# A decoder trunk on one core: the first four attention heads are transposed undivided, with row sums from PE

**Trace summary.** How to read it: one execution, slowest core, us unless ns; L and a number is a source line. 1 busy time by engine, 2 the same in 40 slices (tenths; PEclk the granted TensorE clock), 3 DMA queues, 4 the chain that set the end, 5 groups by cost and what they waited for, 6 DMA issues and landing times.

```text
span 1966.7 us, 23704 instructions
## 1 busy us (share of the span) xinstructions
PE 1943.1 (99%) x9192; PEld 1618.4 (82%) x9192; DVE 1464.6 (74%) x1858; ACT 891.1 (45%) x1244; POOL 219.7 (11%) x163
## 2 busy tenths in 40 slices
PE   8999999999999999999999999999999999999998
PEld 7788888888888888888888888888897898888886
DVE  7999953886767859999843999983369769989722
ACT  5554632352524435545621554562168435554510
POOL 0000011100000031000021000002145440000121
PEclk9999999999999999999999999999999999999999
DMA  4233132331313320422232242223222014222331
GB/s 172 86 120 138 48 115 76 143 134 43 134 43 134 113 102 2 152 104 86 89 102 79 99 155 98 86 89 103 83 90 82 1 55 160 86 86 101 103 99 62
DMA packets 76189, 189.53 MB, mean 96 GB/s; under 512 B 4144, under 2 KB 12336, under 8 KB 73008
## 3 DMA queue, kind: packets, MB, share of 16 engines
q1 hardware_dynamic: 76080, 188.04, 27.4%
HBM read 185.92 MB, written 2.10 MB: 96 GB/s over the span
## 4 chain that ended last, share of the span: by engine, by line
PE 87%; DVE 8%; issue 2%; ACT 2%; SPq 0%; DMA 0%; POOL 0%; DVEq 0%; ACTq 0%
PE bank L2444 12%; PE bank L2446 12%; PE bank L2445 12%; PE bank L2436 12%; PE bank L2437 12%; PE bank L2438 12%; PE bank L2663 3%; PE bank L2665 3%; PE bank L2664 3%; PE bank L2544 2%; DVE part_lo L1560 1%; DVE idx_scores L2245 1%; DVE best L2241 1%; PE bank L2674 1%; PE bank L2920 1%
## 5 line engine op out<-in xcount | busy, mean ns | idle before, releaser
L1022 ACT ACTIVATE part_hi<-quad_w 128x1024 fp32r<-128x1024 f32 x280 | 293.1, 1064 | 279.0 <-PE bank L2446 192.5
L1560 DVE TENSOR_TENSOR part_lo<-quad_w,part_hi 128x1024 fp32r<-128x1024 f32 x280 | 330.5, 1221 | 26.4 <-ACT part_hi L1022 26.1
L2436 PE MATMUL bank<-gated_hi,out_hi 128*128 128x512 f32 x704 | 275.0, 391 | 0.0
L2437 PE MATMUL bank<-gated_lo,out_hi 128*128 128x512 f32 x704 | 274.3, 390 | 0.0
L2438 PE MATMUL bank<-gated_hi,out_lo 128*128 128x512 f32 x704 | 274.3, 390 | 0.0
L2444 PE MATMUL bank<-part_hi,s_hi 128*128 128x512 f32 x640 | 252.7, 395 | 3.0 <-DVE part_lo L1560 3.0
L2446 PE MATMUL bank<-part_hi,s_lo 128*128 128x512 f32 x640 | 249.7, 390 | 0.0
L2445 PE MATMUL bank<-part_lo,s_hi 128*128 128x512 f32 x640 | 249.5, 390 | 0.0
L2444 PE MATMUL bank<-part_hi,xn_hi 128*128 128x512 f32 x608 | 237.7, 391 | 2.5 <-DVE part_lo L1560 2.4
L2446 PE MATMUL bank<-part_hi,xn_lo 128*128 128x512 f32 x608 | 236.9, 390 | 0.0
L2445 PE MATMUL bank<-part_lo,xn_hi 128*128 128x512 f32 x608 | 236.9, 390 | 0.0
(11 more groups left out here) (306 smaller groups left out, 3548.9 us busy)
## 6 DMA issues: line engine op xcount, KB each, us to landing
quad_w<-w_ffn_in SPq DMA_DIRECT2D x80, 1024.0 KB, 7.4
out_raw<-w_ffn_out SPq DMA_DIRECT2D x64, 704.0 KB, 4.1
quad_w<-w_ret_in SPq DMA_DIRECT2D x14, 1024.0 KB, 7.4
rest_raw<-w_ffn_in SPq DMA_DIRECT2D x32, 256.0 KB, 5.2
quad_w<-w_ret_in SPq DMA_DIRECT2D x16, 512.0 KB, 5.0
quad_w<-w_ret_out SPq DMA_DIRECT2D x8, 1024.0 KB, 5.2
w_raw<-w_dsa SPq DMA_DIRECT2D x7, 1024.0 KB, 4.9
x_res<-x_in SPq DMA_DIRECT2D x8, 256.0 KB, 6.1
```

The lines of the kernel that those rows point to most:

```text
L1022: nc.scalar.activation(in_four(part_hi[part_slot(h)]), source, copy).then_inc(part_hi_made, 1)
L1560: nc.vector.tensor_tensor(in_four(part_lo[part_slot(h)]), source, in_four(part_hi[part_slot(h)]).bitcast(FP32), ALU.subtract)\
L2436: mm(to, w_hi_of[:, at:at + width], hi, start=start, stop=False)
L2437: mm(to, w_hi_of[:, at:at + width], lo, start=False, stop=False)
```

**Timings so far.**

| | us |
|---|---|
| median of 3 runs | 1968.48 (1968.37 to 1968.97) |
| profiled execution | 1968.52 |
| its span, first to last instruction | 1966.7 |
| PE busy in the span | 1943.1 |
| DVE busy | 1464.6 |
| ACT busy | 891.1 |

**Computes.**

```
def dsa_attention(h, ...):                       # 8 heads of 128, blocks of 128 queries
    c_q, c_kv, k_idx, w_idx = split(h @ w_in)
    ...
    def block(args):
        score = einsum('btsh,bth->bts', relu(dots), w_b)      # which keys a query may see
        score = where(causal, score, -inf)
        _, sel = top_k(score, 128)
        ...
        logits = einsum('bthr,btkr->bthk', q_lat, c_sel) * dh ** -0.5
        logits = where(valid, logits, -inf)
        p = softmax(logits, axis=-1)
        o_lat = einsum('bthk,btkr->bthr', p, c_sel)
        return einsum('bthr,rhd->bthd', o_lat, w_uv)
    return concat(blocks) @ w_out
```

**Change tried.** For the first quad (steps 0 to 3; `LATE_QUADS = 1`, `LATE_STEPS = 4`) the division is moved behind the product with the values:

- The exponentials of these steps have no accumulator. `invert` does nothing for them. PE transposes the tile when the exponential is done.
- Behind each result PE multiplies a tile of ones with the same transposed tile, into bank 7. That gives the row sum of each query in all 128 partitions, in the layout of the results.
- When the four are there, in DVE's iteration 5 behind `minimum(7)`, `norm_results` takes the reciprocal of bank 7 (128x512) to `sums_inv`, and multiplies bank 5 with it to `o_norm`. High and low part are then made from `o_norm`.
- The result of step 8, which writes bank 5 again, waits for that product and no longer for the low part.
- `minimum(2)` is moved from DVE's iteration 0 to the place ahead of the last early round.
- Counts of `inverted` and `probs_done` are lowered by four. The arrays `sums_inv` and `o_norm` lie in SBUF space that nothing else uses at that time.

```diff
@@ -316,6 +316,7 @@
     o_lo = nc.alloc_sbuf_tensor_at("o_lo", [P, HEADS * SEQ], FP32R, offset=top)
     latent_hi = [place(f"latent_hi{n}", SEQ, FP32R) for n in range(4)]
     latent_lo = [place(f"latent_lo{n}", SEQ, FP32R) for n in range(4)]
+    sums_inv = at("sums_inv", top, SEQ)
     k_idx = place("k_idx", SEQ)
     q_idx_hi = place("q_idx_hi", IDX_HEADS * IDX_DIM // P * SEQ, FP32R)
     idx_scores = place("idx_scores", to_query[BLOCKS])
@@ -339,6 +340,7 @@
     k_at = (probs_at, probs_at + 4 * SEQ, probs_at + 8 * SEQ, top)
     k_idx_hi, k_idx_lo = ([nc.alloc_sbuf_tensor_at(f"{name}{n}", [P, SEQ], FP32R, offset=k_at[i + n])
                            for n in range(2)] for name, i in (("k_idx_hi", 0), ("k_idx_lo", 2)))
+    o_norm = at("o_norm", top, SEQ)
     idx_copy = place("idx_copy", SEQ)
     dsa_square = place("dsa_square", SEQ)
     dsa_diagonal = place("dsa_diagonal", SEQ)
@@ -402,6 +404,7 @@
     weighted, dots_weighed, dots_added = sem("weighted"), sem("dots_weighed"), sem("dots_added")
     inverted = sem("inverted")
     pool_probs_done = sem("pool_probs_done")
+    sums_inverted, o_normed = sem("sums_inverted"), sem("o_normed")
     causal_done, bias_made = sem("causal_done"), sem("bias_made")
     proj_done, proj_copied = sem("proj_done"), sem("proj_copied")
     logits_done, max_done, exp_done, probs_done = (
@@ -443,6 +446,8 @@
     STEPS = [(b, h) for b in range(BLOCKS) for h in range(HEADS)]
 
     POOL_STEPS = range(2 * HEADS, 3 * HEADS)
+    LATE_QUADS = 1
+    LATE_STEPS = 4 * LATE_QUADS
 
 
     ROUNDS_AT = {17: 2, 18: 2, 19: 2, 20: 2, 21: 2, 22: 2}
@@ -676,6 +681,11 @@
 
     def results_bank(q):
         return bank[5 + q % 2]
+
+    def results_of(q):
+
+        of = o_norm if q < LATE_QUADS else results_bank(q)
+        return of[:, :].rearrange("p (h t) -> p h t", h=4)
 
     def early_out():
 
@@ -984,7 +994,7 @@
                 split_unit(u0 + 9)
                 for i in POOL_STEPS:
                     _, _, probs, _, _, at = step_bufs(i)
-                    pool.wait_ge(inverted, i + 1)
+                    pool.wait_ge(inverted, i + 1 - LATE_STEPS)
                     nc.gpsimd.tensor_scalar(probs, probs, row_inv[:, at], None, ALU.mult)\
                         .then_inc(pool_probs_done, 1)
                     if 1 <= i - EARLY_OUT < 5:
@@ -1471,8 +1481,12 @@
 
                     _, _, probs, _, _, at = step_bufs(i)
                     act.wait_ge(max_done, i + 1)
-                    nc.scalar.activation(probs, probs, ACT.Exp, bias=minus_max[:, at], scale=-1.0,
-                                         accum_out=row_sum[:, at]).then_inc(exp_done, 1)
+                    if i < LATE_STEPS:
+                        nc.scalar.activation(probs, probs, ACT.Exp, bias=minus_max[:, at], scale=-1.0)\
+                            .then_inc(exp_done, 1)
+                    else:
+                        nc.scalar.activation(probs, probs, ACT.Exp, bias=minus_max[:, at], scale=-1.0,
+                                             accum_out=row_sum[:, at]).then_inc(exp_done, 1)
 
 
                 for j in range(3 * 8):
@@ -1508,10 +1522,11 @@
                     nc.scalar.activation(to, turned, copy).then_inc(probs_t_copied, 1)
 
                 def result_hi(q):
-                    act.wait_ge(o_done, 4 * (q + 1))
-                    nc.scalar.activation(four_heads(o_hi, q),
-                                         results_bank(q)[:, :].rearrange("p (h t) -> p h t", h=4), copy)\
-                        .then_inc(o_hi_made, 1)
+                    if q < LATE_QUADS:
+                        act.wait_ge(o_normed, q + 1)
+                    else:
+                        act.wait_ge(o_done, 4 * (q + 1))
+                    nc.scalar.activation(four_heads(o_hi, q), results_of(q), copy).then_inc(o_hi_made, 1)
 
                 for i in range(len(STEPS)):
                     copy_probs_t(i)
@@ -2342,25 +2357,38 @@
                 minimum(0)
                 minimum(1)
                 for n in range(EARLY_ROUNDS):
+                    if n == EARLY_ROUNDS - 1:
+                        minimum(2)
                     find_8(last_block)
                     mark_8(last_block)
 
+                def norm_results(q):
+
+                    dve.wait_ge(o_done, 4 * (q + 1))
+                    if q > 0:
+                        dve.wait_ge(o_lo_made, q)
+                    nc.vector.reciprocal(sums_inv[:, :], bank[7][:, :]).then_inc(sums_inverted, 1)
+                    dve.wait_ge(sums_inverted, q + 1)
+                    nc.vector.tensor_tensor(o_norm[:, :], results_bank(q)[:, :], sums_inv[:, :], ALU.mult)\
+                        .then_inc(o_normed, 1)
+
                 def invert(i):
                     at = step_bufs(i)[-1]
+                    if i < LATE_STEPS:
+                        return
                     dve.wait_ge(exp_done, i + 1)
                     nc.vector.reciprocal(row_inv[:, at], row_sum[:, at]).then_inc(inverted, 1)
                     if i - 1 in ROUNDS_AT and i - 1 != CHOICE_STEP:
                         mark_8(last_block)
                     if i not in POOL_STEPS:
                         probs = step_bufs(i)[2]
-                        dve.wait_ge(inverted, i + 1)
+                        dve.wait_ge(inverted, i + 1 - LATE_STEPS)
                         nc.vector.tensor_scalar(probs, probs, row_inv[:, at], None, ALU.mult)\
                             .then_inc(probs_done, 1)
 
                 def result_lo(q):
                     dve.wait_ge(o_hi_made, q + 1)
-                    nc.vector.tensor_tensor(four_heads(o_lo, q),
-                                            results_bank(q)[:, :].rearrange("p (h t) -> p h t", h=4),
+                    nc.vector.tensor_tensor(four_heads(o_lo, q), results_of(q),
                                             four_heads(o_hi, q).bitcast(FP32), ALU.subtract)\
                         .then_inc(o_lo_made, 1)
 
@@ -2382,8 +2410,10 @@
                             find_8(last_block)
                             mark_8(last_block)
                         choice_to_bias(last_block)
-                    if i + 2 < len(STEPS):
+                    if 0 < i < len(STEPS) - 2:
                         minimum(i + 2)
+                    if i - 1 in [4 * q + 4 for q in range(LATE_QUADS)]:
+                        norm_results((i - 5) // 4)
                     if i - 1 in RESULT_AT:
                         result_lo(RESULT_AT.index(i - 1))
                     for n in range(ROUNDS_AT[i] if i in ROUNDS_AT and i != CHOICE_STEP else 0):
@@ -2903,8 +2933,11 @@
                     _, _, probs, turned, _, _ = step_bufs(i)
                     if i in POOL_STEPS:
                         pe.wait_ge(pool_probs_done, POOL_STEPS.index(i) + 1)
+                    elif i < LATE_STEPS:
+                        pe.wait_ge(exp_done, i + 1)
                     else:
-                        pe.wait_ge(probs_done, i + 1 - (len(POOL_STEPS) if i in range(3 * HEADS, 4 * HEADS) else 0))
+                        pe.wait_ge(probs_done, i + 1 - LATE_STEPS
+                                   - (len(POOL_STEPS) if i in range(3 * HEADS, 4 * HEADS) else 0))
                     if i >= 2:
                         pe.wait_ge(probs_t_copied, i - 1)
                     for j in range(b + 1):
@@ -2915,10 +2948,20 @@
                     b, h = STEPS[i]
                     pe.wait_ge(probs_t_copied, i + 1)
                     if i % 4 == 0 and i >= 8:
-                        pe.wait_ge(o_lo_made, i // 4 - 1)
+                        q = i // 4 - 2
+                        if q < LATE_QUADS:
+                            pe.wait_ge(o_normed, q + 1)
+                        else:
+                            pe.wait_ge(o_lo_made, q + 1)
                     for j in range(b + 1):
                         done = mm(tile(results_bank(i // 4), h % 4), tile(v_heads, j * HEADS + h),
                                   tile(step_bufs(i)[4], j), start=j == 0, stop=j == b)
+                    if i < LATE_STEPS:
+                        if i % 4 == 0 and i > 0:
+                            pe.wait_ge(sums_inverted, i // 4)
+                        for j in range(b + 1):
+                            done = mm(tile(bank[7], i % 4), ones[:, :], tile(step_bufs(i)[4], j), start=j == 0,
+                                      stop=j == b)
                     done.then_inc(o_done, 1)
 
                 pe.wait_ge(proj_copied, 3 * 8)
```

**Predicted.** The first 17 attention steps were taken as bound by latency, not PE's rate. A reciprocal of 3.2 us less 0.8 gave +2.4 us, added to the median of 1968.48: 1970.9 us, range 1968.0 to 1973.4.

**Outcome.** Run time stayed within half a per cent, up by 0.19%.

The changed kernel takes 1972.64 us, the median of 20 runs (1971.81 to 1975.56), against 1968.91 for the kernel before (20 runs, 1968.36 to 1971.02): ratio 1.0019, 95% interval 1.0013 to 1.0025. It is slower by 3.7 us where 2.4 was forecast, just inside the 0.2% of 3.9 us. The profiled execution's span is 1972.0 (before 1966.7).

A forecast was written before the change was run, and what follows sets the result against it.

The forecast's parts named there:

- The transposes: Attention steps 0 to 4: PE's transposes start at 1510.54 to 1513.36, number 4 being 1.2 us early.
- The products with ones on PE's path: Steps 0 to 3: the four products, 0.22 us each, 0.89 in all, lie on the path and make PE the limit.
- The move of `minimum(2)` at nothing: DVE ahead of the last early round: the move costs nothing; without DVE's idle time as cover, 0.29 us.
- The length of the reciprocal: DVE behind minimum 7: the 128x512 reciprocal takes 3.2 us, from the one-element row; 0.7 and 6.8 at the ends.
- (a): Rival: a reciprocal element takes eight times an ordinary one, 4.4 us in all, +3.6 us, 1972.1; chance 0.17 with the clock kept.
- (b): Rival: the reciprocal streams like a sum, 0.7 us, shift -0.1 us, 1968.4; chance 0.20.
- The block behind it: DVE's reciprocal and multiplication delay transpose 6 to 1515.54 + R and transpose 7 to 1517.06 + R; shift R - 0.8 us.
- R: Time in us of DVE's reciprocal of a whole bank, 128x512, taken as 3.2.
- Clock kept: PE's granted clock stays at 1.00 over the hole ahead of transpose 6; forecast chance 0.40 with R from 2.5 to 4.
- (c): Rival: PE's clock falls behind the hole and loses some 3 us: +5.4, 1973.9; chance 0.20, shared with R near 6.8.
- Why PE waits 1.64 us before: Ahead of transpose 0: DVE divides step 0 only behind its fourth early round; transpose 0 comes 0.89 us earlier afterwards.

The follow-up runs named there:

- e6_no_ones: The changed kernel without the four products with ones, so the row sums are not made (a time only): 1972.39 us, ratio 1.0018.
- e8_minimum_only: The kernel before with only the minimum of step 2 moved ahead of the last early round: 1969.11 us, ratio 0.9999.
- e2_busy_hole: The changed kernel with 13 products that nothing reads on PE in the hole ahead of transpose 6: 1971.03 us, ratio 1.0011.
- e3_twice: The changed kernel with the large reciprocal made twice, one behind the other: 1975.62 us, ratio 1.0034.
- e4_three_early: The kernel before with three early rounds instead of four, the fourth made in step 17: 1969.25 us, ratio 0.9997.
- e12_ahead: The kernel before with the divisions of steps 0 and 1 ahead of the last early round, as tensor-by-tensor products: 1970.91 us, ratio 1.0008.
- e9_divided_by_act: The kernel before with three early rounds, the fourth in step 17, and ACT dividing steps 0 and 1: 1969.20 us, ratio 1.0001.
- e11_act_busy: The kernel before with three early rounds, ACT dividing steps 0 and 1, and four unread products on PE ahead of transpose 0: 1969.72 us, ratio 1.0005.

**Why the prediction was right or wrong.**

**The transposes.** Right. From the last projection's 1509.41, the predicted starts 1510.54, .92, 1511.73, 1512.54, 1513.36 are distances of 1.13, 1.51, 2.32, 3.13 and 3.95; measured: 1.13, 1.52, 2.37, 3.15 and 3.93.

**The products with ones on PE's path.** Right: e6_no_ones gets 0.45 us back by transpose 6.

**The move of `minimum(2)` at nothing.** Right, by e8_minimum_only. The 0.29 us that it would cost without cover is too much: there it was 0.05 us on the round, and nothing on transpose 0.

**The length of the reciprocal.** Right: 3.36 for the 3.2 taken from the row of one element, and closer than that row, which allowed 0.7 to 6.8, could promise. Rivals (a), 4.4, and (b), 0.7, fall with this row. The estimate of 4.3 us by the Trainium skill (VectorE: DVE Perf Modes, the walkthrough of the 8-slice pipeline) falls too; the measurement decides.

**The block behind it.** Right to 0.1 us. Transpose 6 was put at R + 6.13, that is 9.49 with the measured R, and came at 9.49. Transpose 7 was put at 11.01 and came at 10.88. The shift there is 2.41 us = R - 0.95, for R - 0.8: the forecast's 2.4 is met because a longer R and a larger gain cancel.

**"Clock kept".** This is the step that failed. The forecast took the clock of 1.00 in the earlier trace rows to hold over a hole of R + 0.4; it fell, as in rival (c), and cost 1.43 us. With that the first output product came at 27.45, where the forecast's 1535.4 is the distance 25.99 and e2_busy_hole, with the clock kept, has 26.00. Rival (c) in turn had its price too high: some 3 us, over 6 us of slow pace from the earlier trace rows, with PE as the bound of each step. (The windows from 2 to 8 us, where the first block of the earlier trace rows lies, show a granted clock of 1.00, so the trace doesn't confirm that this pace is that of a fallen clock.) In the changed kernel the slow stretch lasted under 4 us. In e6_no_ones it was longer, from about 1517.1 to 1524.0, and still cost only 1.70: these steps also consist of DVE's and ACT's parts, which TensorE's clock leaves alone. In the three kernels with the reciprocal and a hole the fall cost 1.27 (e3_twice), 1.43 and 1.70 us (e6_no_ones). That the measured time still lies in the range is partly luck: the range ended at the near edge of (c), and (c)'s price was twice too high. The forecast's own condition did not hold.

**Why PE waits 1.64 us before.** Only half of the reason, though the time gained was right. The prediction laid it on DVE's fourth round. In the kernel before, that round and POOL's split happen to end together. The split and the division of step 0 in its timeline:

```profile
1506.60 4.59 POOL L925 TENSOR_TENSOR dsa_out_lo<-w_raw,dsa_out_hi 128x2048 fp32r<-128x2048 f32 x1 [2.67 <-ACT dsa_out_hi L1014]
...
1510.95 0.34 DVE L2357 TENSOR_SCALAR dsa_temp<-dsa_temp,row_inv 128x128 f32<-128x128 f32 x1
```

The division ends at 1511.29, the split at 1511.19. By the round alone e4_three_early had to be earlier; it wasn't, as the division stood until the split was over. The changed kernel escapes both, as it has no division until 1514.40, and the split ends at 1512.63.

The kernel is slower by 3.85 us, then, because 3.36 us of reciprocal stand against the 0.95 that the rest of the change gains, and because the hole that it makes takes PE's clock for another 1.43.

**What to carry to other kernels.**

Delaying a normalisation widens its reciprocal: here from 128x1 per head (0.16 us) to 128x512 (3.36 us), because the queries have become columns. Before moving a division past a product, look at the shape that its reciprocal gets, and at what stands still beside it. When a wait seems to be explained by the queue ahead of the waiting instruction, compare the instruction's own length with its usual one, and look at the other engine's instruction that ends at the same time. A block that makes PE stand can cost more than its own length: here the clock fell behind a hole of 3.8 us, and 3.07 us of products that nothing reads gave the 1.43 us back.

**What was not expected of the hardware.**

- A reciprocal costs 6.27 ns per element: (3358 - 157) / 511, which fits 0.95 us for 128, and six times the 1.05 of an ordinary operation.
- POOL's tensor operation stops a division on DVE (1.86 and 1.93 us for 0.29) in both forms, but not the small reciprocals (0.15 us beside it), the minima (0.28), nor the search for eight (0.69 and 0.68).
- The granted clock can fall after short waits: of 1.63 us (e4_three_early), and of 1.69 and 1.22 us (e12_ahead), while it held over 1.64 in the kernel before. It fell some 5 us behind PE's last work in the changed kernel, and about 2.4 us in e6_no_ones. The Trainium skill (TensorE: Matmul & The Clock Gate, What's actually happening) says that the gate looks at activity in stretches that run on freely, so that it matters where in one the work lands. These falls fit that; no run here steers it.
- It falls at the kernel's start too, in some executions. In 4 of the 14 profiled ones (after, e9_divided_by_act, e11_act_busy, e12_ahead) it is at 0.50 for some microseconds between 8 and 16 us, behind a wait on PE of 1.96 to 2.97 us; in the other ten this wait was 0.45 to 2.14 us and the clock held. The last projection product starts at 1510.63 to 1512.07 in the four, at 1509.35 to 1509.78 in the ten. All kernels have the same instructions there.
- So the kernel before loses clock in some of its executions as well: of its 93 executions beside the experiments, 46 have a mean granted clock of 0.999 and a median of 1968.59 us, 41 have 0.998 and 1969.61, 6 have 0.997 and 1971.05. In which stage they lose it, no trace shows.
